# Differential attention on 8 cores: the scaling of the first weight matrix of a chunk on VectorE, in front of the combination

### Which function is being tuned?

```python
def attend_block(args):
    q_blk, blk = args                      # 128 queries, 4 heads, 2 components of 64
    s = jnp.einsum('bqhcd,bkhcd->bhcqk', q_blk, k)
    q_pos = blk * Q_BLOCK + jnp.arange(Q_BLOCK)
    causal = k_pos[None, :] <= q_pos[:, None]
    p = jax.nn.softmax(jnp.where(causal, s, NEG_INF), axis=-1)
    attn = p[:, :, 0] - lam * p[:, :, 1]
    return jnp.einsum('bhqk,bkhe->bqhe', attn, v)
...
o_b = (rms_norm(o_b, da_norm_w) * (1.0 - LAMBDA_INIT)).astype(x.dtype)
o_b = o_b.reshape(B, T, DA_WIDTH) * jax.nn.silu(z_b)
```

### Which lines change?

`scale` leaves the program of GpSimd. VectorE does the same product with `tensor_scalar`, whose factor is one column of F, directly in front of the combination of the same chunk; the combination waits for it by the same semaphore as before. GpSimd keeps the reciprocal root (`rstd`) and the low part of the gated output (`out_lo`), once per group of two blocks.

```diff
--- before.py
+++ after.py
@@ GpSimd @@
-            def scale(y):
-                b, c = CHUNKS[y]
-                s, cols = b % EBUF, slice(c * NB, c * NB + width(b, c))
-                if c == 0:
-                    pool.wait_ge(s_fc, FC.after(b, "F"))
-                nc.gpsimd.tensor_tensor(E[:, s, 0, cols], E[:, s, 0, cols], F[:, s, 0, c:c + 1].to_broadcast([P, width(b, c)]),
-                                        ALU.mult).then_inc(s_sc, 1)
-
...
             for turn in turns:
-                if turn["tail"] is not None and turn["tail"] < CU:
-                    scale(turn["tail"])
                 if "mean" in turn["group"]:
                     rstd(turn["group"]["mean"])
@@ VectorE @@
             def combine(y):
                 b, c = CHUNKS[y]
                 s, cols = b % EBUF, slice(c * NB, c * NB + width(b, c))
+                if c == 0:
+                    dve.wait_ge(s_fc, FC.after(b, "F"))
+                nc.vector.tensor_scalar(E[:, s, 0, cols], E[:, s, 0, cols], F[:, s, 0, c:c + 1], None, ALU.mult).then_inc(s_sc, 1)
                 dve.wait_ge(s_sc, y + 1)
                 nc.vector.scalar_tensor_tensor(E[:, s, 0, cols], E[:, s, 1, cols], F[:, s, 1, c:c + 1], E[:, s, 0, cols],
                                                ALU.mult, ALU.add).then_inc(s_cb, 1)
```

### What did one profiled run look like?

One profiled execution on the slowest core, in us unless ns is written; L12 is line 12 of the kernel. 1 busy time (PEld: TensorE's weight loads), 2 busy tenths in 40 slices (PEclk: granted clock), 3 DMA queues, 4 the chain that ended last, 5 costly groups with the idle time before them and its releaser, 6 DMA issues. The chain is left out here.

```text
span 883.5 us, 14595 instructions; the slowest of 8 cores (863.0 to 883.5 us)
## 1 busy us (share of the span) xinstructions
PE 787.5 (89%) x5602; PEld 688.3 (78%) x5602; DVE 515.4 (58%) x1061; ACT 391.1 (44%) x793; POOL 169.0 (19%) x172
## 2 busy tenths in 40 slices
PE   3899999999939999999999986998999579887598
PEld 2799997888738888888888886998999446666596
DVE  3444443433533646599988877662245368995691
ACT  4545542321323675757322253435434377663440
POOL 1000001542210221223000300000010314343330
PEclk9999999999979999999989888988989879998699
DMA  6633324232352344344324788679989283164351
GB/s 165 218 108 108 117 42 129 75 93 74 96 143 48 95 118 122 94 116 135 111 70 108 190 204 217 194 184 256 258 173 248 79 173 80 49 196 150 120 167 48
DMA packets 158538, 118.63 MB, mean 134 GB/s; under 512 B 24834, under 2 KB 136450, under 8 KB 158466
## 3 DMA queue, kind: packets, MB, share of 16 engines
q1 hardware_dynamic: 158468, 117.68, 49.0%
HBM read 80.43 MB, written 36.18 MB: 132 GB/s over the span
## 5 line engine op out<-in xcount | busy, mean ns | idle before, releaser
L58 PE MATMUL ap_ps<-ap_w_hi,h_hi 128*128 128x260 f32 (+1 forms) x400 | 135.3, 338 | 4.5 <-DVE ap_w_lo L407 3.1
L60 PE MATMUL ap_ps<-ap_w_hi,h_lo 128*128 128x260 f32 (+1 forms) x400 | 132.3, 331 | 0.0
L59 PE MATMUL ap_ps<-ap_w_lo,h_hi 128*128 128x260 f32 (+1 forms) x400 | 132.0, 330 | 0.0
L58 PE MATMUL cd_ps<-h_hi,cd_kv_hi 128*128 128x512 f32 x256 | 108.8, 425 | 9.8 <-DVE cd_kv_lo L1107 9.8
L60 PE MATMUL cd_ps<-h_hi,cd_kv_lo 128*128 128x512 f32 x256 | 103.5, 404 | 0.0
L59 PE MATMUL cd_ps<-h_lo,cd_kv_hi 128*128 128x512 f32 x256 | 103.0, 402 | 0.0
L58 PEld LDWEIGHTS ap_ps<-ap_w_hi,h_hi 128*128 128x128 f32 x400 | 78.9, 197 | 11.2 <-DVE ap_w_lo L407 3.8
L1131 DVE SCALAR_TENSOR_TENSOR cd_acc<-cd_ps,taps,cd_acc 128x512 f32<-128x512 f32 (+2 forms) x96 | 71.9, 749 | 24.5 <-ACT cd_acc L949 22.1
L60 PEld LDWEIGHTS ap_ps<-ap_w_hi,h_lo 128*128 128x128 f32 x400 | 78.8, 197 | 6.3
L59 PEld LDWEIGHTS ap_ps<-ap_w_lo,h_hi 128*128 128x128 f32 x400 | 78.9, 197 | 5.8
L58 PEld LDWEIGHTS cd_ps<-h_hi,cd_kv_hi 128*128 128x128 f32 x256 | 50.4, 197 | 18.5 <-DVE cd_kv_lo L1107 10.2
(11 more groups left out here) (267 smaller groups left out, 1902.4 us busy)
## 6 DMA issues: line engine op xcount, KB each, us to landing
w_stage<-in_w_in SPq DMA_DIRECT2D x52, 512.0 KB, 7.4
early_left<-in_x SPq DMA_DIRECT2D x16, 512.0 KB, 4.3
k_s<-early_left SPq DMA_DIRECT2D x32, 256.0 KB, 2.8
a_s<-cd_out_t SPq DMA_DIRECT2D x32, 256.0 KB, 3.2
early_keys<-k_s SPq DMA_DIRECT2D x24, 256.0 KB, 7.5
v_s<-ap_v_out SPq DMA_DIRECT2D x16, 256.0 KB, 2.3
kt_s<-cd_KT_u SPq DMA_DIRECT2D x16, 256.0 KB, 2.1
lt_s<-cd_LT_u SPq DMA_DIRECT2D x16, 256.0 KB, 2.4
```

The lines of the kernel that those rows point to most:

```text
L58: nc.tensor.matmul(out, w_hi, x_hi, start=first, stop=False)
L59: nc.tensor.matmul(out, w_hi, x_lo, start=False, stop=False)
L60: return nc.tensor.matmul(out, w_lo, x_hi, start=False, stop=last)
```

### How long did it take before?

| | before |
|---|---|
| median of 3 runs | 874.05 us |
| time of the profiled execution | 885.2 us |
| its span, slowest core (7) | 883.5 us (863.0 to 883.5 over the cores) |
| TensorE busy | 787.5 us (89%) |
| VectorE busy | 515.4 us (58%) |
| ScalarE busy | 391.1 us (44%) |
| GpSimd busy | 169.0 us (19%) |

### What was predicted before the run?

VectorE and TensorE were taken to share the bound. VectorE's 14.4 - 13.6 - 4.8 = -4.0 us, with filled waits and an earlier tail, less TensorE's limit, gave about 6 us less: 868 us, range 863.5 to 872.5.

### Faster or slower?

The changed kernel takes 865.63 us (median of four runs, 864.12 to 866.79).

The account below looks back on a forecast made before the run.

Parts of the forecast that it names:

- That VectorE and TensorE share the bound here: Where the change acts: in one 12 us stretch TensorE busy throughout, VectorE 10.46; in another VectorE 11.93, TensorE 9.57.
- What the product costs on VectorE: 32 added products of up to 128x512 on VectorE: 0.42 us each, 0.45 a chunk with the combination's dependence, 14.4 us.
- The rival that the product would be as slow as the combination: VectorE's product at one element a cycle, 0.74 us: 10 us more, 878 us in all; no chance of its own given.
- That GpSimd's products hold VectorE, for 13.6 us,: Holding in SBUF removed: combinations 4.4 us, 128x8 differences 2.6, other small steps and group operations about 6.6; 13.6 in all.
- The plain balance of VectorE, -4.0 us,: VectorE's added products less the holding and its waits for GpSimd's product: 14.4 - 13.6 - 4.8 = -4.0 us.
- what comes on top: Added to VectorE's balance: perhaps 2 of 6.5 us of waits before output copies used up, and an earlier tail end.
- The tail behind the last maxima: Three GpSimd products (3.48 us) hold combinations and TensorE; the last would end some 2 us earlier, part already counted.
- TensorE is saturated in half of the turns, so what VectorE gains there can't shorten them: A limit on the gain in half of attention's turns, set against the two additions; no size of its own given.

### Why the direction was right and the size too small

**The main cause.** The change is faster because GpSimd's 32 products, each reading and writing SBUF, held VectorE up, and VectorE's time bounds attention in a good part of its turns. With the products left out on every engine the stage (first maxima to the last low part) fell from 114.6 to 96.7 us, so they cost 17.9 us; VectorE's own products cost 6.8 us (96.7 to 103.5). The difference is the 11.1 us of the result (ratio of the kernel 0.9871). That the activity and not the hand-over of the result does most of it shows in two runs in which GpSimd does the same 32 products on a spare tile that nobody waits for. Beside the change they made the stage 20.2 us longer (ratio 1.0101 against 0.9871). With no product on VectorE the stage took 111.0 us, 14.3 more than without any product, which leaves 3.6 for the combination's wait. By the times of the whole kernel these two parts are 9 and 8 us; how they divide is not settled.

**That VectorE and TensorE share the bound here** (one 12 us stretch had TensorE busy throughout, another VectorE for 11.93 us) was right as a picture of the kernel before. After the change VectorE sets the pace: a second product in each chunk, 16 us more of VectorE's time, made the stage 15.0 us and the kernel 13 us longer.

**What the product costs on VectorE** was put at 0.42 us, 0.45 with the combination's dependence on it, 14.4 us in all. Measured are 0.482 us, and 0.52 from its start to the combination's. Against the run without any product it adds 15.3 us, 14.2 of busy time and 1.1 of gaps. The estimate took 0.15 us as the fixed part, from the smallest operations. The two widths of the product (medians of 0.41 us at 384 columns, 0.48 at 512) put it at 0.20 and the rate at nearly two elements a nanosecond. The combination, 0.62 and 0.75 us at these widths, has half that rate. The rival that the product would be as slow as the combination (0.74 us, 878 us in all) is ruled out by that. The Trainium skill, VectorE: DVE Perf Modes, section "Mode 2×_2P — use both read ports for one tensor", says that a float32 `tensor_scalar` from SBUF gets twice the rate by using both read ports and that `tensor_tensor` does not; the trace agrees, with 0.07 us for 128 more columns against 0.13 for the two-input combination.

**That GpSimd's products hold VectorE, for 13.6 us,** was right in kind and a little low. VectorE's busy time in the stage is 90.30 us before and 75.72 without any product, 14.6 us of holding. By operation, before against after, the combinations lost 4.7 us (28.2 to 23.5) and the 128x8 difference 2.6 (3.9 to 1.3), about as estimated; the other steps lost 7.6, where 6.6 was put. The Trainium skill, SBUF — State Buffer, section "SBUF: two separate sides", says that VectorE and GpSimd share a pair of ports by an exclusive lock held for the whole instruction, against VectorE operations with two SBUF inputs or in a two-port mode. The trace agrees: two-input steps of 128x8 took up to 1.04 us in place of 0.16 and a 128x256 `tensor_scalar` 1.13 in place of 0.29, while the reciprocal (0.15 us, under a product of GpSimd too) and the maxima from PSUM (0.664 before, 0.666 after) kept their times.

**The plain balance of VectorE, -4.0 us,** was the product's 14.4 less the 13.6 of holding and the 4.8 of waiting for GpSimd. It came out as 15.3 - 14.6 - 4.8 = -4.1. That it is so close is luck: both terms were about 1 us too low, and the errors cancel.

**The step that failed is the size of what comes on top.** A longer turn was to use up perhaps 2 us of VectorE's waits in front of the output copies, with a little more in the tail, and TensorE's saturation was to take part of the gain away. These waits alone fell by 4.6 us (7.8 to 3.2), and all of VectorE's waits for TensorE by 7.5 (15.5 to 8.0). What governs them shows when the runs are set side by side (profiled cores, us):

| | VectorE waits for TensorE | TensorE waits for combinations |
|---|---|---|
| before | 15.5 | 13.3 |
| no product on any engine | 16.8 | 1.6 |
| GpSimd's on a spare tile, none on VectorE | 13.1 | 10.5 |
| the change | 8.0 | 6.1 |
| the change, and GpSimd's on a spare tile | 7.3 | 22.2 |
| the change, with VectorE's product twice | 6.6 | 17.0 |

VectorE's waits are 13 to 17 us wherever it has no product in front of its combinations, and 7 to 8 wherever it has one, however long TensorE in its turn waits for the combinations. So the product fills them: 15.3 us of VectorE's time added to the run without any product cost only 6.5 us of stage, because 8.8 of waits were filled. The holding does not: 17.2 us of it, in the run with spare products and none on VectorE, filled only 3.7 (16.8 to 13.1). A likely reason, argued from the timelines and not tested by itself, is where they lie. A product of 0.5 us stands in every turn. The holding comes in bunches behind the factors, where four products of GpSimd run for 4.71 us on end, and the turns beside them keep their waits. Over like turns the time from one pair of maxima to the next goes from 1.7 to 4.5 us before and from 2.2 to 3.4 after.

**The tail behind the last maxima** was forecast to end some 2 us earlier. It gained 3.7 us in the median, and 4.4 in the run with the product moved for the last eight chunks alone. Rows of the last block of the kernel before:

```profile
808.96 3.48 POOL L1781 TENSOR_TENSOR at_E<-at_E,at_F 128x512 f32<-128x512 f32 x3
810.03 1.51 DVE L1920 SCALAR_TENSOR_TENSOR at_E<-at_E,at_F 128x512 f32<-128x512 f32 x1 [1.82 <-POOL at_E L1781]
...
811.59 0.66 PE L2018 MATMUL at_psA<-ident,at_E 128*128 128x128 f32 x4 [2.81 <-DVE at_E L1920]
```

The combination waits 1.82 us for its product and is then held by the next one (1.51 us in place of 0.75), and TensorE stands for 2.81 us behind both. After the change the combination at the same place is:

```profile
795.00 0.75 DVE L1913 SCALAR_TENSOR_TENSOR at_E<-at_E,at_F 128x512 f32<-128x512 f32 x1
...
795.81 0.66 PE L2011 MATMUL at_psA<-ident,at_E 128*128 128x128 f32 x4 [0.66 <-DVE at_E L1913]
```

The forecast had this chain, and at full clock its size too: on the four cores where TensorE's granted clock stayed up until the last microseconds (0, 2, 5 and 6) the tail took 25.8 us before, 2.7 to 3.0 more than after. On the other four (1, 3, 4 and 7) it took 27.7 to 28.4, 4.6 to 5.3 more than after, and there the granted clock fell to half twice within the tail. The second time on core 7 came 0.9 us after TensorE had stood idle for those 2.81 us; below are that stretch, whose granted clock is the 0.50, and the matmuls for the output behind the wait, first there and then on core 0.

```profile
812.46:815.87 3.41, 3.41 (x19) 3.41 (x18) 1.68 (x4) 1.02 (x2) 0.00 (x0) 0.50 0.00 0
812.09 1.57 PE L2030 MATMUL at_psO<-at_V,at_aT 128*128 128x128 f32 x8
794.20 1.06 PE L2030 MATMUL at_psO<-at_V,at_aT 128*128 128x128 f32 x8
```

After the change no core shows such a fall before the last microseconds of the tail. So about a microsecond of the median gain is TensorE's clock, a term that the forecast did not have.

**"TensorE is saturated in half of the turns, so what VectorE gains there can't shorten them"** was too strong: the stretch with maxima became 7.0 us shorter. A limit of that kind shows in the kernel without any product, where VectorE waits 16.8 us for TensorE and TensorE only 1.6 for combinations.

### What carries over to other kernels?

When one engine's operations slow another's, look at the small ones: here a mean of 526 ns against a median of 164 for a 128x8 step gave the hold away. No wait in the profile names it, and in the stage times it cost more (14.3 us) than the wait that the profile does name (3.6). Work moved onto the bounding engine is cheap as long as it fills waits that recur in every turn, and it costs nearly its full time once they are filled: the first 15 us cost 6.8 of stage, the next 16 cost 15.0. So the sum should count all waits of the bounding engine that such work can fill (15.5 us here, 8.0 left), and not the one line of them that stands out (7.8).

### What did the runs show of the hardware that had not been expected?

- GpSimd and VectorE alternate when both have SBUF operations waiting: in the stretch of four GpSimd products in 4.71 us, a combination (1.09 us in place of 0.75) and a 128x8 difference (1.00 us in place of 0.16) got through in between. The tiny operation took about as long as the large one.
- The same 32 GpSimd products cost 14.3 us of stage beside a VectorE without its own products, and 20.2 us beside one with them. Little of this is a longer hold: VectorE's busy time grew by 17.2 us in the one case (75.72 to 92.95) and by 19.1 in the other (89.93 to 108.99). Most of the rest lies in the waits: VectorE's waits for TensorE gave way by 3.7 us in the first case (16.8 to 13.1), by 0.7 in the second (8.0 to 7.3).
- TensorE's granted clock can fall within a tail of 28 us: before, it went from 1.0 to 0.5 (2.4 to 1.2 GHz) twice on four of the eight cores, and eight matmuls then took 1.57 us in place of 1.06. The other four cores had waits of the same length at the same place (2.81 us on core 0 as on core 7) and kept 1.0; what decided it is not shown.
